# A hybrid decoder trunk on eight cores: one branch's gate projection moved from the first stage of a layer to the second, the stick-breaking carry as a step of its own, and projections in quarters

**Profile.** How to read it: one execution, slowest core, us unless ns; L and a number is a source line. 1 busy time by engine, 2 the same in 40 slices (tenths; PEclk the granted TensorE clock), 3 DMA queues, 4 the chain that set the end, 5 groups by cost and what they waited for, 6 DMA issues and landing times.

```text
span 2900.9 us, 56915 instructions; the slowest of 8 cores (2878.7 to 2900.9 us)
## 1 busy us (share of the span) xinstructions
PE 2501.6 (86%) x18960; PEld 1199.8 (41%) x18960; DVE 1633.7 (56%) x2583; ACT 1745.2 (60%) x2589; POOL 500.2 (17%) x781
## 2 busy tenths in 40 slices
PE   2887889798898976999978889898889978689997
PEld 0344444353344432444433444444343534234443
DVE  4789981146544442655568898603655444345555
ACT  3756664388878795222346667536988788922223
POOL 1535332000000000111025344300001000011100
PEclk8989999998999996999988789999999999789998
DMA  5733215710110003433366231264101100054424
GB/s 144 110 48 53 40 30 113 145 25 18 17 32 9 17 12 87 82 75 73 102 161 95 38 56 27 51 162 73 19 12 27 29 15 11 15 125 76 80 62 174
DMA packets 116175, 184.41 MB, mean 64 GB/s; under 512 B 14528, under 2 KB 41408, under 8 KB 115904
## 3 DMA queue, kind: packets, MB, share of 16 engines
q0 software_dynamic: 52656, 82.50, 19.3%
q1 hardware_dynamic: 63248, 98.27, 11.2%
HBM read 220.22 MB, written 42.34 MB: 91 GB/s over the span
## 4 chain that ended last, share of the span: by engine, by line
PE 58%; DVE 13%; issue 9%; ACT 9%; DMA 8%; POOL 1%; DVEq 1%; SPq 0%; ACTq 0%; POOLq 0%
PE ps L2557 19%; PE ps L2758 7%; PE ps L2567 4%; PE ps L2579 4%; PE ps L2600 4%; PE ps L2605 3%; DMA gs<-s_fst 3%; DVE s_dacc L2028 3%; PE ps L2587 3%; PE ps L2614 2%; PE ps L2767 2%; PE ps L2369 2%; ACT s_spb L1883 1%; ACT s_pe L1911 1%; ACT s_wv L1890 1%
## 5 line engine op out<-in xcount | busy, mean ns | idle before, releaser
L2557 PE MATMUL ps<-s_hT,s_wb 128*128 128x512 bf16 x2688 | 643.9, 381 | 8.6 <-ACTq L1586 6.4
L2557 PEld LDWEIGHTS ps<-s_hT,s_wb 128*128 128x128 bf16 x2688 | 254.0, 98 | 319.3 <-issue 35.2
L1967 ACT ACTIVATE s_sg<-ps,s_bgh 128x512 f32<-128x512 f32 x192 | 132.0, 687 | 417.7 <-PE ps L2557 415.0
L2175 DVE TENSOR_TENSOR s_run<-s_run,s_spb 128x1024 bf16<-128x1024 bf16 (+3 forms) x288 | 173.8, 603 | 331.1 <-PE ps L2605 247.8
L1890 ACT ACTIVATE s_wv<-ps 128x1024 bf16<-128x1024 f32 (+2 forms) x320 | 285.6, 895 | 101.9 <-PE ps L2605 95.8
L1876 ACT ACTIVATE s_ez<-ps 128x1024 f32<-128x1024 f32 (+2 forms) x320 | 285.5, 892 | 51.2 <-PE ps L2591 37.1
L1883 ACT ACTIVATE s_spb<-s_ez 128x1024 bf16<-128x1024 f32 (+2 forms) x320 | 297.3, 929 | 7.0
L1664 POOL DMA_DIRECT2D s_wb<-w_in x252 | 138.1, 550 | 785.2 <-PE ps L2557 305.4
L2369 PE MATMUL ps<-s_hT,s_wb 128*128 128x512 bf16 x1024 | 249.9, 397 | 23.9 <-DMA s_wb<-w_in 9.9
L2028 DVE SCALAR_TENSOR_TENSOR s_dacc<-s_dxin,s_dncw,s_dacc 128x512 f32<-128x512 f32 x288 | 238.1, 838 | 25.7 <-ACT s_dacc L1788 14.5
L2567 PE MATMUL ps<-s_hT,s_wb 128*128 128x512 bf16 x1024 | 244.8, 391 | 1.8 <-ACT s_dnrs L1869 1.7
(11 more groups left out here) (261 smaller groups left out, 3837.0 us busy)
## 6 DMA issues: line engine op xcount, KB each, us to landing
s_wb<-w_in POOLq DMA_DIRECT2D x252, 256.0 KB, 4.6
gs<-s_fst SPq DMA_DIRECT2D x64, 256.0 KB, 4.1
s_kg<-gs SPq DMA_DIRECT2D x64, 256.0 KB, 6.4
s_xt<-xT SPq DMA_DIRECT2D x4, 2048.0 KB, 12.8
s_oRT<-xT SPq DMA_DIRECT2D x4, 2048.0 KB, 9.2
zs<-s_fst SPq DMA_DIRECT2D x64, 128.0 KB, 2.2
s_fst<-zs SPq DMA_DIRECT2D x64, 128.0 KB, 2.2
s_wout<-w_out POOLq DMA_DIRECT2D x16, 256.0 KB, 6.5
```

The lines of the kernel that those rows point to most:

```text
L2557: i = pe.matmul(ps[b][:, :], lhsT=wb(w)[:, k, :], rhs=hT[:, k, tsl(u)], start=(k == 0), stop=(k == 7))
```

**Old kernel.**

- time, median of 3 runs: 2904.17 us (2903.3 to 2926.62)
- the profiled execution, its own time: 2902.5 us
- its span, slowest core (core 5): 2900.9 us
- TensorE matmul (PE) busy: 2501.6 us, 86%
- ScalarE (ACT) busy: 1745.2 us, 60%
- VectorE (DVE) busy: 1633.7 us, 56%
- GpSimd (POOL) busy: 500.2 us, 17%
- mean granted TensorE clock of that core: 0.925

**Reference program.**

```python
for l in range(DEPTH):                       # DEPTH = 2
    h = rmsnorm(x, norm_g[l])
    proj = jnp.einsum('bsd,de->bse', h, w_in[l])
    # split: sb_q k v z (512 each), dn_q k v z a b, rt_q k v z, mem_q, gate_logits (4 * 1024)
    o_sb  = stick_breaking_attention(q, k, v) * jax.nn.silu(sb_z)     # 8 heads of 64
    o_dn  = rmsnorm(gated_delta_rule(...), dn_norm_g[l]) * jax.nn.silu(dn_z)
    o_rt  = head_groupnorm(retention_chunkwise(...)) * jax.nn.silu(rt_z)
    o_mem = memory_cross_attention(mem_q, mem, mem_norm_g[l], w_mem_kv[l])
    gates = jax.nn.sigmoid(gate_logits + b_gate[l])                   # one per branch and channel
    merged = sum(gates[:, :, i] * einsum(o_i, w_br_i[l]) for i in branches)
    x = x + einsum(merged, w_out[l])
# stick-breaking: A[t,s] = beta_ts * prod_{s<j<t} (1 - beta_tj): a cumulative sum of logs
# from the newest key block to the oldest, with a carry from block to block
```

**Modification.** The DeltaNet gates are projected in the second stage: `sg_lane` makes the 32 products at the lowest rank, `sg_ev_lane` has VectorE copy each out of PSUM raw, in f32, and stores it to HBM. The third stage loads them as before, and ScalarE now applies their tanh there, in place (`kt_lane`, `kg_t`). The first stage's fill lane keeps only the 32 `z` products. Of a stick-breaking step's cumulative-sum matmuls, those with the carry (`negones`) are a step `sb_cy` of their own, ahead of the triangular ones (`trineg`); it waits for the step's exp and for the carry, and the VectorE addition that makes the next carry waits for `sb_cy` and no longer for the triangular matmuls. All projections of the second stage are issued in four quarters in place of two halves. `weave` takes a rank function; in the second stage it puts the retention and memory lanes first whenever their work made so far is behind the stick-breaking steps done. The buffers for `z` and for the gates are separate now.

```diff
 
 
-def weave(P, lanes):
+def weave(P, lanes, rank=lambda k: k):
...
                 continue
             s = max(P.start(eng, toks, e[2][3] if len(e[2]) > 3 else None), P.bank_at(room) if room else 0.0)
-            key = (s, e[0])
+            key = (s, rank(e[0]))
             if best is None or key < best[0]:
                 best = (key, e)
...
     def fill_jobs(l):
         for blk in range(8):
-            yield "z", blk, ("w_in", l, C_SBZ + blk * 128 if blk < 4 else C_RTZ + (blk - 4) * 128, 128)
-        for dc in range(8):
-            yield "g", dc, ("w_in", l, C_G + KEPT * D + dc * 128, 128)
+            yield blk, ("w_in", l, C_SBZ + blk * 128 if blk < 4 else C_RTZ + (blk - 4) * 128, 128)
 
     def fill_lane(D):
-        for what, i, src in fill_jobs(D["l"]):
+        for i, src in fill_jobs(D["l"]):
             w = None
...
     def fill_ev_lane(D):
         n = 0
-        for _ in range(64):
+        for _ in range(32):
             while not D["fill"]:
...
             free = D["fst"].get(n - RING)
             yield ("act", [p["mm"], free], 0, "silu")
             D["fill"].pop(0)
-            u = P.unit("f_ev", l=D["l"], what=what, i=i, tc=tc, n=n, p=p, free=free)
+            u = P.unit("f_ev", i=i, tc=tc, n=n, p=p, free=free)
             u["t"] = read(p)
-            P.est("act", 0.6 if what == "z" else 0.69, [p["mm"], free], u["t"], "silu")
-            v = P.unit("f_st", what=what, i=i, tc=tc, n=n, t=u["t"])
+            P.est("act", 0.6, [p["mm"], free], u["t"], "silu")
+            v = P.unit("f_st", i=i, tc=tc, n=n, t=u["t"])
...
 
     def s_phase(l):
         ring["banks"] = (5, 6, 7)
-        X = dict(l=l, qkv={}, over={}, steps=[], z=[], ln=[], run={}, tri={}, w={}, av={}, ob=[], ms=[], q=[], f=[], zfree={}, rope={}, rv={}, kd={}, qc={}, scm={},
-                 kv={}, Sb={}, o={}, norms=[], robs=[], free={}, mq={}, mem=None, pn=[], pt={}, st=None)
-        weave(P, [sb_w_lane(X), sb_z_lane(X), sb_tri_lane(X), sb_e_lane(X), sb_run_lane(X), sb_av_lane(X), sb_ob_lane(X),
-                  ev_lane(X, X["q"]), sb_proj_lane(X), m_lane(X), m_tr_lane(X), ev_lane(X, X["f"]), r_proj_lane(X), r_lane(X), r_rob_lane(X), r_norm_lane(X)])
+        X = dict(l=l, qkv={}, over={}, steps=[], z=[], ln=[], run={}, tri={}, cy={}, w={}, av={}, ob=[], ms=[], q=[], f=[], sg=[], zfree={}, rope={}, rv={}, kd={}, qc={}, scm={},
+                 kv={}, Sb={}, o={}, made=0, norms=[], robs=[], free={}, mq={}, mem=None, pn=[], pt={}, st=None)
+        lanes = [sb_w_lane(X), sb_z_lane(X), sb_tri_lane(X), sb_cy_lane(X), sb_e_lane(X), sb_run_lane(X), sb_av_lane(X), sb_ob_lane(X),
+                  ev_lane(X, X["q"]), sb_proj_lane(X), m_lane(X), m_tr_lane(X), ev_lane(X, X["f"]), r_proj_lane(X), r_lane(X), r_rob_lane(X), r_norm_lane(X), sg_ev_lane(X), sg_lane(X)]
+        total = 1.75 * 56 + 1.6 * 16 + 1.5 * 16 + 0.8 * 16
+
+        def rank(k):
+            if k < len(lanes) - 9 or k >= len(lanes) - 2:
+                return k
+            made = 1.75 * X["made"] + 1.6 * len(X["pn"]) + 1.5 * len(X["norms"]) + 0.8 * len(X["robs"])
+            return k - 100 if made / total < len(X["w"]) / 160 / 0.93 else k
+
+        weave(P, lanes, rank)
         barrier()
+
+    def sg_lane(X):
+        for dc in range(8):
+            w = None
+            for tc in range(NT):
+                while len(X["sg"]) >= 1:
+                    yield lambda: len(X["sg"]) < 1
+                yield ("pe", [], 1)
+                w = w or P.weight(("w_in", X["l"], C_G + KEPT * D + dc * 128, 128))
+                p = product()
+                for q in range(4):
+                    if q:
+                        yield ("pe", [], 0)
+                    P.unit("pq", ws=[w], w=w, tc=tc, q=q, p=p)
+                    P.est("pe", 0.45, [p["free"]], p["mm"] if q == 3 else None)
+                w["done"] = p["mm"]
+                X["sg"].append((dc, tc, p))
+            P.over(w)
+
+    def sg_ev_lane(X):
+        st = {}
+        for n in range(32):
+            while not X["sg"]:
+                yield lambda: X["sg"]
+            dc, tc, p = X["sg"][0]
+            free = st.get(n - 2)
+            yield ("dve", [p["mm"], free], 0)
+            X["sg"].pop(0)
+            u = P.unit("sg_ev", n=n, p=p, free=free)
+            u["t"] = read(p)
+            P.est("dve", 0.69, [p["mm"], free], u["t"])
+            v = P.unit("sg_st", i=dc, tc=tc, n=n, t=u["t"])
+            v["st"] = st[n] = (f"g_st{n % 2}", P.t(f"g_st{n % 2}", 16))
+            P.at[v["st"]] = P.at[u["t"]] + 4.0
+        P.gates = [st[30], st[31]]
 
     def sb_order():
         n = 0
 
     def sb_tri_lane(X):
         for n in range(160):
-            while len(X["ln"]) <= n or (n and not X["steps"][n][1]["first"] and n - 1 not in X["run"]):
-                yield lambda: len(X["ln"]) > n and (n == 0 or X["steps"][n][1]["first"] or n - 1 in X["run"])
+            while len(X["ln"]) <= n or (n and not X["steps"][n][1]["first"] and n not in X["cy"]):
+                yield lambda: len(X["ln"]) > n and (n == 0 or X["steps"][n][1]["first"] or n in X["cy"])
             _, k, u = X["steps"][n]
-            u["carry"] = None if k["first"] else X["run"][n - 1]
-            u["c1"] = None if k["first"] else X["steps"][n - 1][1]["c0"]
-            yield ("pe", [u["ln"], u["carry"]], 0)
+            yield ("pe", [u["ln"]], 0)
             u["tri"] = X["tri"][n] = ("sb_tri", P.t("sb_tri"))
             P.unit("sb_tri", u=u)
-            P.est("pe", 0.08 + (512 - k["c0"]) / 512 * (0.43 if k["first"] else 0.86), [u["ln"], u["carry"]], u["tri"])
+            P.est("pe", 0.08 + (512 - k["c0"]) / 512 * 0.45, [u["ln"]], u["tri"])
+
+    def sb_cy_lane(X):
+        for n in range(160):
+            while len(X["steps"]) <= n or "e" not in X["steps"][n][2] or (n and not X["steps"][n][1]["first"] and n - 1 not in X["run"]):
+                yield lambda: len(X["steps"]) > n and "e" in X["steps"][n][2] and (n == 0 or X["steps"][n][1]["first"] or n - 1 in X["run"])
+            _, k, u = X["steps"][n]
+            if k["first"]:
+                continue
+            u["carry"] = X["run"][n - 1]
+            u["c1"] = X["steps"][n - 1][1]["c0"]
+            yield ("pe", [u["e"], u["carry"]], 0)
+            u["cy"] = X["cy"][n] = ("sb_cy", P.t("sb_cy"))
+            P.unit("sb_cy", u=u)
+            P.est("pe", 0.08 + (512 - u["c1"]) / 512 * 0.45, [u["e"], u["carry"]], u["cy"])
 
     def sb_run_lane(X):
         for n in range(160):
-            while n not in X["tri"]:
-                yield lambda: n in X["tri"]
+            while len(X["ln"]) <= n or not (X["steps"][n][1]["first"] or n in X["cy"]):
+                yield lambda: len(X["ln"]) > n and (X["steps"][n][1]["first"] or n in X["cy"])
             _, k, u = X["steps"][n]
             if k["last"]:
+                while n not in X["tri"]:
+                    yield lambda: n in X["tri"]
                 X["run"][n] = u["tri"]
                 continue
-            toks = [u["ln"], None if k["first"] else u["tri"]]
+            toks = [u["ln"], None if k["first"] else u["cy"]]
             yield ("dve", toks, 0)
             u["run"] = X["run"][n] = ("sb_run", P.t("sb_run"))
             P.unit("sb_run", u=u)
...
             P.est("dve", 0.69, [u["av"]], v["ob"])
             X["ob"].append(v["ob"])
 
-    def half_products(kind, X, w, tc, out):
+    def quarter_products(kind, X, w, tc, out):
         p = product()
-        for half in range(2):
-            if half:
+        for q in range(4):
+            if q:
                 yield ("pe", [], 0)
-            P.unit(kind, ws=[w], w=w, tc=tc, half=half, p=p)
-            P.est("pe", 0.88, [p["free"]], p["mm"] if half else None)
+            P.unit(kind, ws=[w], w=w, tc=tc, q=q, p=p)
+            P.est("pe", 0.45, [p["free"]], p["mm"] if q == 3 else None)
         w["done"] = p["mm"]
+        X["made"] += out is not X.get("sb_out")
         out.append(p)
...
+                    X["sb_out"] = ps_ = []
+                    yield from quarter_products("pv" if xi == 2 else "pq", X, w, tc, ps_)
                     X["q"].append(("sb_ev", dict(l=l, hp=hp, xi=xi, tc=tc, p=ps_, free=X["over"].get((hp - 2, d)))))
                 P.over(w)
...
             dc, tc = n // 4, n % 4
             while n >= 4 and n - 4 not in M["kfree"]:
                 yield lambda: n - 4 in M["kfree"]
-            u = P.unit("g_ld", n=n, dc=dc, tc=tc, after=[*P.kept, M["kfree"].get(n - 4)])
-            u["ld"] = M["kept"][dc, tc] = (f"g_ld{n % 4}", P.t(f"g_ld{n % 4}", 16))
+            u = P.unit("g_ld", n=n, dc=dc, tc=tc, after=[*P.gates, M["kfree"].get(n - 4)])
+            u["ld"] = (f"g_ld{n % 4}", P.t(f"g_ld{n % 4}", 16))
             P.at[u["ld"]] = P.clk["pe"] + 4.0
+            M["kld"].append(u)
             yield ("pe", [], 0)
+
+    def kt_lane(M):
+        for n in range(32):
+            while len(M["kld"]) <= n:
+                yield lambda: len(M["kld"]) > n
+            g = M["kld"][n]
```

(83 more changed lines are left out.)

13 lines of the change are left out of this document (4 added, 9 removed).

**Effect.** Faster: a run takes 3.3% less time than it did.

The changed kernel took 2815.8 us (median of 4 runs, 2811.8 to 3081.5) against 2905.1 us for the kernel before beside it (median of 4). The ratio is 0.967, 95% interval 0.962 to 0.973: faster by 3.3%.

A forecast was written before the change was run, and what follows sets the result against it. TensorE was taken to bound both ends of the change, sharing the second stage's limit with ScalarE. Terms: 2904 - 110 + 50 - 16 = 2828 us, stated as 2832 us, 8 times in 10 between 2790 and 2886.

The forecast's parts named there:

- The time saved in the first stages: End of each first stage: 256 back-to-back gate matmuls leave the path, 54.8 us per layer, 109.6 us in both.
- The cost in the second stages: Second stages: returning gate matmuls lengthen each by 25 us, 50 us in both, before 16 us back from better order.
- the better order: Second stages: early carry, quarters and retention in step with stick-breaking give back 8 us per layer, 16 us in both.
- idle time and the lowered clock: Second stage: TensorE idles 72 us from 550 to 1100 us, and the lowered clock hides more of the gate products.
- a bit over half: Second stage: this share of the gate products' 54.8 us per layer falls into gaps; 25 us per layer lengthens it.
- The step that failed: Second stage: carry, quarters and rank shorten each step's wait by a matmul pair and spread work evenly, 16 us in both.
- The copies and the tanh: Second-stage VectorE copies and third-stage ScalarE tanh, 32 of 0.69 us each, on engines half idle or more: counted as nothing.
- The other side: Second stage: gate products and rank delay stick-breaking, ScalarE waits: 110 us back plus 30, 2935 us; slower over 1%: 0.06.

**Why the prediction was right in its sum and wrong in one of its reasons.**

**Main cause.** The kernel is faster because 256 matmuls per layer left the end of the first stage, where nothing else was left to do and each of them was on the path, for the second stage, where TensorE has idle time and a lowered clock. In the first layer only fill products ran in the last 77 us of the first stage before, and in the last 21 us after. With this move alone, and the carry, the halves and the order as before, the kernel took 2834.2 us against 2903.2 us before; with the other three parts but the gates left in place it took 2909.2 us. The forecast was 2832 us, between 2790 and 2886 (its terms add up to 2828); the kernel took 2815.8 us. Over both layers the sum was -110 + 34 us and came out as -111 + 26 us.

**The time saved in the first stages.** Forecast was 109.6 us, from 0.214 us per matmul in a stretch with only such products. The first stages came out 52.6 and 58.8 us shorter, 111.4 us on the slowest cores and 109.8 us as the mean of the eight.

**The cost in the second stages.** Forecast was 50 us for the move, less 16 us for the better order, 34 us. Measured were 26.2 us more, 1208.2 against 1182.0 us, and 40.0 us for the move alone. The reasons named were idle time and the lowered clock. As means of the six cores with all their matmul records, of the 109.6 us of added work 52.7 us went into idle time of TensorE (164.3 to 111.6 us), 26.4 us made the stages longer, and 30.5 us came off the old matmuls while the clock rose from 0.91 and 0.93 to 0.96 and 0.97; that the clock is the cause of these 30.5 us is argued. The prediction said that "a bit over half" would not lengthen the stages. With the move alone it was 69.6 of 109.6 us, 64%.

**The step that failed: what the other three parts give.** The three parts are the carry's own step ahead of the triangular matmuls, the quarters, and the rank that puts retention and memory work first when it is behind. The prediction gave them 16 us, since the carry ahead of the triangular matmuls would "take a matmul pair out of each step's wait". The sum came near, 1222.0 - 1208.2 = 13.8 us less second stage than with the move alone, but counting the three as gains that each bring time by themselves was wrong. The named effect is there: with the gates moved, quarters in place and no rank, the early carry cut the time that ScalarE's stick-breaking exponentials wait for TensorE in layer 0's second stage from 82.6 to 57.7 us, and stick-breaking ended 43 us sooner. Yet the kernel took 0.978 of the time before with it and 0.977 without, since the stage then went on for 76 us with the retention branch alone. The even spread had a price that the prediction left out: adding the rank alone raised these waits from 82.6 to 112.2 us and cost 1.5% (0.992). Only both together gave 1.0% (0.967): the rank makes stick-breaking the branch that ends the stage, and the early carry makes that branch shorter, 607.4 us against 628.1 us. An even end is thus not enough, as the slowest of the four kernels has it too. Where the gates had stayed in the first stage, the three parts gave nothing: the second stages took 1188.6 against 1182.0 us, within what two traces differ by, and the whole kernel was 0.15% slower. With the pair 13 of the 32 gate products are still there to run beside the last quarter of the stage, at a clock of 0.90, and with the rank alone 2, at 0.80; what part of the gain this is was not isolated, and neither was the share of the quarters.

**The copies and the tanh.** They were counted as nothing. VectorE took 22.0 us more per second stage and ScalarE 22.2 us per third, and the third stages together were 2.8 us longer on the slowest cores and 6.2 us shorter as the mean of the eight. Nothing of it shows in the time.

**The other side.** The strongest way to a slower kernel was that gate products make ScalarE wait for stick-breaking matmuls. It is real and small. With the gates moved and nothing else changed, the time that ScalarE's stick-breaking exponentials wait for TensorE rose in layer 0's second stage from 75.8 to 93.2 us, 17.4 us, and the stage grew by 18.4 us; in the changed kernel this time is 90.8 us and the stage is 11.6 us longer than before. The views of ScalarE's waits, before (545 to 1131 us of the span) and after (482 to 1086 us); columns: what waited and for what, us in total, times, longest:

```profile
ACT s_wv L1890 <- PE ps L2605: 48.1, 50, 1.9
...
ACT s_ez L1876 <- PE ps L2591: 19.0, 25, 1.8
ACT s_ez L1876 <- PE ps L2587: 7.7, 12, 1.7
```

```profile
ACT s_wv L1960 <- PE ps L2674: 32.2, 43, 3.3
ACT s_ez L1946 <- PE ps L2661: 26.1, 20, 2.8
ACT s_ez L1946 <- PE ps L2665: 25.3, 31, 3.0
...
ACT s_wv L1960 <- PE ps L2692: 7.2, 1, 7.2
```

The first exponential of a step waits longer for the scores in the changed kernel (51.4 against 26.7 us), and the last one less for the cumulative-sum matmuls (32.2 against 48.1 us). The three parts do this and not the gates: with the gates left in the first stage the waits are 52.7 us for the scores and 25.7 us ahead of the last exponential. The longer wait for the scores goes with the rank, which raised it from 21.5 to 53.3 us with a merged carry. Nor was the room used up: with every gate product computed twice, the second stages grew by only another 19.9 us.

**What to carry to other kernels.**

Filler work belongs where an engine has gaps and a lowered clock, not where it only lengthens a tail behind a barrier: the same 110 us of matmuls cost their full time at the end of one stage and 20 to 40 us inside the next. Judge a change to the order only together with the work it is to order: the early carry and the rank gave nothing, or harm, one at a time, and 1.0% as a pair. Look at the last tenth of a stage: if one branch ends long before the drain, a shorter wait in that branch is worth nothing, and the stage is as long as what is left alone. Before reading small shares of busy time, compare the counts of matmuls and of weight loads: here 64 missing matmul records on the slowest core made the added busy time 14 us too small.

**What the runs showed of the hardware.**

Of the added matmuls about half went into idle time, a third came off the other matmuls, and a fifth lengthened the span. With the gates outside, once and twice in the second stage (the carry, the quarters and the rank alike), its mean granted clock was 0.92 and 0.93, then 0.96 and 0.97, then 0.99 in both layers. As means of the six cores that have all their matmul records, over both layers:

| gate products in the second stage | span | TensorE busy | TensorE idle |
|---|---|---|---|
| none | 1182.0 us | 1016.1 us | 165.9 us |
| once | 1202.4 us | 1090.8 us | 111.6 us |
| twice | 1224.7 us | 1165.4 us | 59.3 us |

Each 109.6 us of work added about 75 us of busy time, took 52 to 54 us of idle time and lengthened the span by 20 and 22 us. The missing 35 us each time are in the other matmuls, which is what a higher clock would do; no run holds the clock fixed to show it.

Where stick-breaking ends the stage, the stage's length goes with ScalarE's waits. In layer 0 the second stage less the waits of the stick-breaking exponentials for TensorE is 520.0 us before (595.8 - 75.8), 521.0 with the three parts but the gates outside (599.4 - 78.4), 516.6 in the changed kernel (607.4 - 90.8), 519.8 with the products twice (615.3 - 95.5) and 515.9 with the rank and a merged carry (628.1 - 112.2). Where retention runs alone for 76 us it is 558.8 us (616.5 - 57.7).

The two levels show in single rows. In the changed kernel the clock stands at 0.50, which is 1.2 GHz, while TensorE waits at the barrier for weights, and at 0.58 in the first 7 us of matmuls behind it (windows over all engines, core 6):

```profile
1092.00:1099.00 7.00, 0.00 (x0) 0.00 (x0) 0.00 (x0) 0.72 (x1) 0.45 (x1) 0.50 1.03 230
1099.00:1106.00 7.00, 6.67 (x19) 2.53 (x20) 0.69 (x1) 0.00 (x0) 0.00 (x0) 0.58 1.09 259
```

And within the second stage, in the kernel with the merged carry (timeline of core 1: start, us, engine, line), the same pair of matmuls takes 0.59 us at one time and 1.03 us at another, some 4 us later, after TensorE had waited 2.26 us for ScalarE:

```profile
1001.36 0.59 PE L2660 MATMUL ps<-s_spb,s_k_trineg 128*128 128x512 bf16 x2 [0.70 <-ACT s_spb L1939]
...
1004.64 0.61 PE L2647 MATMUL ps<-s_mT 64*128 64x512 bf16 x2 [2.26 <-ACT s_wv L1946]
...
1005.75 1.03 PE L2660 MATMUL ps<-s_spb,s_k_trineg 128*128 128x512 bf16 x2
```

The granted clock was 1.00 from 999 to 1003 us and 0.64 from 1003 to 1007 us there. The Trainium skill's page "TensorE: Matmul & The Clock Gate" (Part 1: The HAM clock gate) says that the default state is throttled and activity releases it, and gives 426.7 ns from start to start of 512-wide matmuls at 1.2 GHz and 215.7 ns at 2.4 GHz. The trace agrees at the upper level: 234 fill matmuls in 50 us at a clock of 1.00 are 213.7 ns each. For the lower level the nearest row is the first merge group behind that barrier, 16 matmuls in 6.35 us or 0.40 us each, in a stretch at 0.58. Gate products between stick-breaking steps are thus more than filler: the stage that held more of them ran at a higher granted clock.
